# Differential attention: the sum of the two maps on GpSimd, and 26 identity products ahead of the first modulation

**Trace summary.** The page is one execution under the profiler, slowest core; times in us unless marked ns, Lnnn a source line. Parts: engine busy times, 40 slices in busy tenths (PEclk is TensorE's granted clock), DMA queues, the critical chain, the costliest instruction groups (busy, mean ns, idle before and its releaser), DMA issues.

```text
span 2450.5 us, 33381 instructions
## 1 busy us (share of the span) xinstructions
PE 2401.6 (98%) x12741; PEld 2009.1 (82%) x12741; DVE 1474.1 (60%) x2518; ACT 1190.1 (49%) x2278; POOL 29.9 (1%) x55
## 2 busy tenths in 40 slices
PE   7999999899999999899999999999999999999999
PEld 5978888678888888788887888878888888888887
DVE  3555564876557445565548676665679844566565
ACT  5553223653247332564336455464556554544643
POOL 1100000000000000000000000000000000000000
PEclk9999999999999999999999999999999999999999
DMA  7413553134530222234531623555555561655654
GB/s 253 104 30 104 167 150 86 44 100 133 157 93 10 87 86 78 69 117 130 146 94 41 193 87 92 193 172 185 161 190 185 185 189 40 217 174 163 197 168 133
DMA packets 165007, 318.80 MB, mean 130 GB/s; under 512 B 10470, under 2 KB 22624, under 8 KB 164336
## 3 DMA queue, kind: packets, MB, share of 16 engines
q1 hardware_dynamic: 161552, 303.67, 40.0%
q0 software_dynamic: 3296, 12.98, 1.9%
HBM read 313.46 MB, written 3.15 MB: 129 GB/s over the span
## 4 chain that ended last, share of the span: by engine, by line
PE 90%; DVE 6%; ACT 2%; issue 2%; DMA 0%; SPq 0%; DVEq 0%; ACTq 0%
PE bank L872 24%; PE bank L874 24%; PE bank L873 24%; PE bank L914 7%; PE bank L1061 5%; PE bank L1023 1%; DVE neg_max L2255 1%; DVE w_low_part L1774 1%; PE bank L1034 1%; PE bank L1189 1%; PE bank L1122 1%; PE bank L1148 0%; PE bank L1040 0%; PE bank L946 0%; PE bank L1037 0%
## 5 line engine op out<-in xcount | busy, mean ns | idle before, releaser
L1774 DVE TENSOR_TENSOR w_low_part<-w_raw,w_high_part 128x1024 fp32r<-128x1024 f32 (+3 forms) x544 | 636.8, 1186 | 510.8 <-ACT w_high_part L1265 508.7
L1265 ACT ACTIVATE w_high_part<-w_raw 128x1024 fp32r<-128x1024 f32 (+3 forms) x544 | 552.3, 1031 | 688.5 <-PE bank L874 688.3
L872 PE MATMUL bank<-w_high_part,h_high 128*128 128x512 f32 (+3 forms) x2128 | 817.1, 384 | 5.9 <-DVE w_low_part L1774 2.1
L874 PE MATMUL bank<-w_high_part,h_low 128*128 128x512 f32 (+3 forms) x2128 | 806.9, 379 | 0.0
L873 PE MATMUL bank<-w_low_part,h_high 128*128 128x512 f32 (+3 forms) x2128 | 806.0, 379 | 0.0
L872 PEld LDWEIGHTS bank<-w_high_part,h_high 128*128 128x128 f32 x2128 | 400.1, 188 | 83.5 <-DVE w_low_part L1774 6.0
L874 PEld LDWEIGHTS bank<-w_high_part,h_low 128*128 128x128 f32 x2128 | 399.9, 188 | 74.7
L873 PEld LDWEIGHTS bank<-w_low_part,h_high 128*128 128x128 f32 x2128 | 400.4, 188 | 71.3 <-issue 0.2
L1590 ACT ACTIVATE stage<-bank,neg_max 128x512 f32<-128x512 f32 (+1 forms) x240 | 147.1, 615 | 123.9 <-DVE neg_max L2255 71.1
L1061 PE MATMUL bank<-v,probs_turned 128*128 128x128 f32 x1280 | 173.9, 276 | 0.0
L914 PEld LDWEIGHTS bank<-ident,stage 128*128 128x128 f32 (+1 forms) x1112 | 127.3, 139 | 51.7 <-issue 38.6
(11 more groups left out here) (315 smaller groups left out, 2491.1 us busy)
## 6 DMA issues: line engine op xcount, KB each, us to landing
w_raw<-in_w_in_dram SPq DMA_DIRECT2D x160, 512.0 KB, 3.6
w_raw<-in_a_w_in_dram SPq DMA_DIRECT2D x96, 512.0 KB, 4.2
w_raw<-in_b_w_in_dram SPq DMA_DIRECT2D x80, 512.0 KB, 4.3
w_raw<-in_w_branch_dram SPq DMA_DIRECT2D x48, 512.0 KB, 3.9
w_raw<-in_w_mod_dram SPq DMA_DIRECT2D x37, 512.0 KB, 4.2
w_raw<-in_a_w_out_dram SPq DMA_DIRECT2D x32, 512.0 KB, 4.6
w_raw<-in_c_w_in_dram SPq DMA_DIRECT2D x32, 512.0 KB, 3.7
w_raw<-in_w_out_dram SPq DMA_DIRECT2D x16, 512.0 KB, 3.9
```

The costliest lines, as they stand in the source:

```text
L872: pe.matmul(o, high, wh, start=(k == 0), stop=False)
L874: mm = pe.matmul(o, low, wh, start=False, stop=(k == u.kt - 1))
L1265: nc.scalar.activation(WH[:, n % PART_SLOTS, 0:kt, 0:width], raw[:, 0:kt, 0:width], ACT.Copy).then_inc(*S.up("w_high", c))
L1774: v.tensor_tensor(WL[:, s, 0:kt, 0:width], raw[:, 0:kt, 0:width], WH[:, s, 0:kt, 0:width].bitcast(F32), ALU.subtract).then_inc(*S.up("w_lo ...
```

**Timings so far.**

| | before |
|---|---|
| time, median of 3 | 2450.35 us (2450.02 to 2450.39) |
| the profiled execution: its time, its span | 2452.31 us, 2450.5 us |
| TensorE matmul busy | 2401.6 us (98%) |
| VectorE busy | 1474.1 us (60%) |
| ScalarE busy | 1190.1 us (49%) |
| GpSimd busy | 29.9 us (1%), 55 instructions |
| chain that ended last | TensorE 90%, VectorE 6%, ScalarE 2%, issue 2% |

**Computes.**

```python
def diff_attend(q, k, v, lam):
    s = jnp.einsum('bqhmd,bkhmd->bhmqk', q * (DIFF_HD ** -0.5), k)
    p = jax.nn.softmax(s.astype(jnp.float32), axis=-1)
    a = (p[:, :, 0] - lam * p[:, :, 1]).astype(v.dtype)
    return jnp.einsum('bhqk,bkhd->bqhd', a, v)
...
    silu_c = jax.nn.silu(c)
    silu_cc = jax.nn.silu(c_ctx)
    for l in range(DEPTH):
        mod_lat = silu_c @ w_mod[l] + b_mod[l]
        mod_ctx = silu_cc @ w_mod[l] + b_mod[l]
...
        x, ctx = hybrid_layer(...)
```

**Modification.** In `combine`, VectorE formed the ratio -lam * sum0 / sum1 and then, in one instruction with two inputs, stage = spare * ratio + stage. Now GpSimd forms -lam * sum0 (`map_weight`), one item ahead; VectorE forms 1 / sum1 and scales the second map in place by both factors (`map_scaled`); GpSimd adds the two maps (`maps_mixed`), which is what TensorE waits for before it turns them. ScalarE's write of the second map waits for the sum of two items before. `head_norm` on ScalarE waits for the last sum. In front of the first modulation ride TensorE makes 26 products of the identity with itself, 128 x 128, into a bank whose result nobody reads.

```diff
--- before.py
+++ after.py
@@ -49,6 +49,7 @@
 RAW_SLOTS = 5
 PART_SLOTS = 4
 KT = 2
+WARM_UP = 26
 FIRST_LANDING = (7, 11, 8, 12, 5, 9, 6, 10, 0, 1, 2, 3, 4, 8, 12, 11, 0, 1, 2, 3, 4)
 
 
@@ -711,6 +712,24 @@
             def rows(name, src, at, count, which):
                 load(ROWS[at:at + count, which, :], src, "rows_landed")
 
+            def mix_maps(l, qt):
+
+                def weight(n, t, h):
+                    pool.wait_ge(*S.emptied(("s", l, 1, t, h, 0)))
+                    nc.gpsimd.tensor_scalar(CC[:, n % 4, 1:2], LS[:, t % 2, 0, h:h + 1], NLAM[:, l:l + 1], None,
+                                            ALU.mult).then_inc(*S.up("map_weight", (l, t, h)))
+
+                todo = items(l, 1, qt)
+                weight(0, *todo[0])
+                for n, (t, h) in enumerate(todo):
+                    nk = P * len(key_tiles(t))
+                    p0, p1 = stage(n)[:, 0:nk], spare(n)[:, 0:nk]
+                    if n + 1 < len(todo):
+                        weight(n + 1, *todo[n + 1])
+                    pool.wait_ge(*S.at("map_scaled", (l, t, h)))
+                    nc.gpsimd.tensor_tensor(p0, p0, p1, ALU.add).then_inc(*S.up("maps_mixed", (l, t, h)))
+                    S.same("probs", (l, 1, t, h), "maps_mixed")
+
             def load_window(l, qt):
 
                 for t in qt:
@@ -746,6 +765,7 @@
                 for j in range(2):
                     pool.wait_ge(*S.emptied((("t", 0, 0, j), t)))
             load(acc_spill, ACC[:, :, :].rearrange("p t d -> p (t d)"), "acc_saved")
+            mix_maps(0, ALL_TILES)
             for m in range(2):
                 pool.wait_ge(*S.filled(("s", 0, 1, ALL_TILES[-1], DH - 1, m)))
             pool.wait_ge(S.sem("acc_saved"), 16)
@@ -757,6 +777,7 @@
                 x = dram["ctx"] if t in CTX_TILES else dram["x"]
                 load(X[:, t, :], x[0, P * (t % 2):P * (t % 2) + P, :], f"x{t}_back")
 
+            mix_maps(1, LAT_TILES)
             load_window(1, LAT_TILES)
             for h in (SH - 2, SH - 1):
                 pool.wait_ge(*S.filled(("s", 1, 2, LAT_TILES[-1], h, 0)))
@@ -923,6 +944,8 @@
                 pe.wait_ge(S.sem("cond_landed"), 32)
                 pe.wait_ge(S.sem("ident_landed"), 16)
                 turn("cond", [(ROWS[0:2 * KD, 2, :], 0)])
+                for _ in range(WARM_UP):
+                    pe.matmul(banks[POOL["wide"][3]][:, 0:P], IDENT[:, :], IDENT[:, :], start=True, stop=True)
 
             def small():
                 pass
@@ -1585,7 +1608,11 @@
                             act.wait_ge(*S.filled(("pt", l, r, *todo[i - ring])))
                         for m in range(MAPS[r]):
                             key = ("s", l, r, t, h, m)
-                            dst = probs_at(r, i) if m == 0 else take_spare()
+                            dst = probs_at(r, i) if m == 0 else spare(i)
+                            if m and i < 2:
+                                act.wait_ge(*S.nth("spare_read", spares[0]))
+                            elif m:
+                                act.wait_ge(*S.at("maps_mixed", (l, *todo[i - 2])))
                             act.wait_ge(*S.at("neg_max", key))
                             nc.scalar.activation(dst[:, 0:nk], ps(key)[:, 0:nk], ACT.Exp, bias=NM[:, i % 8, m:m + 1],
                                                  scale=-1.0 if r == 2 else 1.0,
@@ -1617,6 +1644,7 @@
 
             def head_norm(l, qt):
                 load_table(ACT.Sqrt)
+                act.wait_ge(*S.at("maps_mixed", (l, qt[-1], DH - 1)))
                 act.wait_ge(*S.at("head_variance", l))
                 nc.scalar.activation(STAT[:, 1, 8 * qt[0]:32], STAT[:, 1, 8 * qt[0]:32],
                                      ACT.Sqrt).then_inc(*S.up("head_deviation", l))
@@ -2277,13 +2305,9 @@
                 dve.wait_ge(*S.emptied(("s", l, 1, t, h, 1)))
                 dve.wait_ge(*S.emptied(("s", l, 1, t, h, 0)))
                 link(v.reciprocal(c[:, 0:1], LS[:, t % 2, 1, h:h + 1]))
-                link(v.scalar_tensor_tensor(out=c[:, 1:2], in0=LS[:, t % 2, 0, h:h + 1],
-                                            scalar=NLAM[:, l:l + 1], in1=c[:, 0:1], op0=ALU.mult, op1=ALU.mult))
-                p0 = stage(n)[:, 0:nk]
-                v.scalar_tensor_tensor(out=p0, in0=spare(spares[0])[:, 0:nk], scalar=c[:, 1:2], in1=p0,
-                                       op0=ALU.mult, op1=ALU.add).then_inc(*S.up("spare_read", ("p1", l, t, h)))
-                S.same("probs", (l, 1, t, h), "spare_read")
-                spares[0] += 1
+                dve.wait_ge(*S.at("map_weight", (l, t, h)))
+                p1 = spare(n)[:, 0:nk]
+                v.tensor_scalar(p1, p1, c[:, 0:1], c[:, 1:2], ALU.mult, ALU.mult).then_inc(*S.up("map_scaled", (l, t, h)))
 
             def outputs(l, r, t, g):
                 n = GROUP[r]
```

**Predicted.** VectorE was taken to set the pace in the second branch's attention, TensorE to be the limit around it. Savings of 5.5 (layer 0), 1 (layer 1) and 1 (identity products) sum to 7.5 us off 2450.35: 2443 us, range 2437 to 2451.

**Effect.** The kernel needs nearly the same time, 0.33% less.

| | before | after |
|---|---|---|
| median of 6 runs each | 2450.28 us (2449.85 to 2450.39) | 2442.04 us (2441.68 to 2442.32) |
| ratio | | 0.9967, 95% interval 0.9956 to 0.9977 |
| the profiled execution: its time, its span | 2452.31 us, 2450.5 us | 2441.74 us, 2439.9 us |

The change makes the kernel 8.2 us faster (0.33%). The two profiles lie 10.6 us apart, because the profiled execution of before is 2 us above the median of its kernel; a comparison of the two traces alone reads too much into the change.

A forecast was written before the change was run, and what follows sets the result against it.

The forecast's parts named there:

- Step 1: Second branch's attention, layers 0 and 1: TensorE, the limit around it, can give back only its idle time, 8.2 and 2.2 us.
- the first reading: Second branch's attention: VectorE sets the pace, busy 57.64 of 60.00 us in layer 0 and 34.11 of 37.00 in layer 1.
- Step 2: Second branch's attention: of TensorE's idle time the change saves 5.5 of 8.2 us in layer 0, 1 of 2.2 in layer 1.
- Step 3: VectorE per latent item: weight gone (0.22 us), two-map product made a scaling (0.27 less), about 0.49 us freed; context items somewhat less.
- Step 4: Sum on GpSimd: TensorE turns an item three items later, so a 512-key add under about 1.3 us should be ready.
- The way to slower: GpSimd's add and handshakes outlast 2.3 us or hold up VectorE's reads: 48 items cost 0.3 us each, about 2465 us; slower 0.13.
- Step 5: Start of the kernel: identity products fill a wait for first weights and speed later riders; 3.4 us possible, 1 us counted.

**Why the prediction was right: VectorE's freed time closes TensorE's gaps.**

The prediction said 2443 us, 7.5 us less than before; measured were 2442.04 us, 8.2 us less. **The cause of the gain is the sum on GpSimd: alone, without the identity products, it gives 2442.32 against 2450.20 us, 7.9 us.** The traces divide them into 6.0 us in layer 0 and 1.9 us in layer 1, from the first to the last score of the stage. The mechanism is VectorE's time per item. That is shown for layer 1, where VectorE was given back all that the change frees: the stage took its old 49.1 us, once 0.88 us are taken off by which a weight split had to wait for GpSimd's add; up to that split the scores agree within 0.05 us as they are. For layer 0 two runs point the same way without closing the sum. With VectorE forming the ratio itself again, 3.5 us of the gain were lost (2445.50 us); with useless small operations behind the scaling, 1.7 us (2443.71 us). No run of these kernels lies in the range of the changed kernel's runs (2441.68 to 2442.32 us).

Where the keys are 256, TensorE's time follows VectorE's. From the fifth score to the 17th, twelve items, TensorE took 19.1 us with VectorE at 1.51 us per item (before), 17.6 at 1.38 (ratio on VectorE), 16.9 at 1.31 (small useless operations) and 16.6 after the change, where VectorE would need 1.18 but mostly waits for TensorE. Where the keys are 512 there is a small rest: with the ratio on VectorE and with the small useless operations an item takes VectorE the same 2.04 to 2.05 us, and yet layer 1 takes 47.9 us in the former and 47.6 in the latter. In the former TensorE waits for the sum itself, 1.9 us in six waits over both layers. So the hand-over over GpSimd has a price of its own, of some tenths of a microsecond, and no gain of its own shows.

**Step 1, TensorE can give back only its idle time: right.** It was idle for 8.2 and 2.2 us in the two stages, and the gain of 7.9 us stays under that. Of VectorE's time some 0.46 us are freed per item of 512 keys (from 2.31 us, start to start, to 1.85), yet TensorE goes on at 2.37 us per item as before. So the first reading, that VectorE sets the pace in both stages, was too broad: for plain items of 512 keys TensorE does, and in the window of layer 1 before the change it was the busier of the two (34.82 against 34.11 us). TensorE wins where VectorE had fallen behind it. In layer 0 that is 2.5 us over twelve items of 256 keys, 2.3 us over the five items from the 17th to the 22nd score, where a weight split and an output come on top, and 1.2 us over the last ten. VectorE's timeline after the change, one item of 512 keys while it is the one that is behind:

```profile
470.82 1.28 DVE L2283 TENSOR_REDUCE neg_max<-bank 128x1 f32<-128x512 f32 x2
472.02 0.15 DVE L2307 RECIPROCAL map_ratio<-row_sums 128x1 f32<-128x1 f32 x1
472.21 0.55 DVE L2310 TENSOR_SCALAR stage<-stage,map_ratio 128x512 f32<-128x512 f32 x1
472.67 1.28 DVE L2283 TENSOR_REDUCE neg_max<-bank 128x1 f32<-128x512 f32 x2
```

From 470.82 to 472.67 are 1.85 us. In the trace before the same stretch ran from 478.44 to 480.75.

**Step 2, 5.5 us in layer 0 and 1 us in layer 1: the first near, the second half of it.** Measured were 6.0 and 1.9 us by the traces, and putting only layer 1 back costs 2.2 us in the median (2444.24 us). What the estimate missed in layer 1 is that the 2.2 us of idle time in the window of before came from an execution in which TensorE was granted half its clock (1.2 of 2.4 GHz) from 1292 to 1295 us, behind two waits of TensorE of 0.92 and 0.76 us within 2.5 us, so that slow matmuls filled part of its gaps. A trace of the same code without it has 3.1 us of idle time for the same 239 matmuls, and 1.3 us are left after the change.

**Step 3, a freed 0.49 us per item from 0.22 + 0.27: right in size, wrong in its parts.** A scaling of 128x512 elements by two factors takes 0.55 us (30 of 32; 0.586 in the mean, with the two of 1.17), not the 0.48 of the scaling that the price was taken from, which is of the same size. From start to start, the scaling takes 0.46 us where the product took 0.66, which frees 0.20 us instead of 0.27; the small operation that forms the ratio took 0.26 instead of 0.22.

**Step 4, GpSimd's add is ready if it takes less than about 1.3 us: right, with little to spare.** It takes 1.27 us and follows the weight (0.40 us). TensorE waited for it once for 0.5 us in the stage of layer 0, and its pace of 2.37 us per item did not change. That one wait is not the add's length: a weight split on VectorE, begun 0.35 us earlier, held up GpSimd's weight (1.02 us instead of 0.28 to 0.49), and the add began late. The Trainium skill (GPSIMD Engine Reference, Engine selection) puts two-input operations on GpSimd at about twice VectorE's time; measured is 1.27 against 0.75 us, 1.7 times, which beats the 1.5 us worked out from that page. How long an add may be was not tested by itself; with the ratio formed on VectorE, one that was held up to 2.18 us made TensorE wait 0.8 us. The way to slower, the add outlasting an item of 2.3 us or holding up VectorE's reads, cost nothing that shows: weight and add fill 1.7 us of an item, and the only VectorE operations that an add held up are the last scalings of the two stages; neither was followed by a wait of TensorE for the sum.

**Step 5, the identity products save 1 us: too much.** In the medians they are worth 0.3 us at most with the sum on GpSimd (2442.32 to 2442.04) and nothing without it (2450.20 to 2450.28). Their trace does look like a gain, with the first projection at 36.34 instead of 38.70 us. But the execution that the trace of before shows was 2 us above its own median, as were the two others in which the first projection came at 38.60 us; and one of these had the 26 products and no other change: riders that took 0.61 us took 1.00 again at 15.7 us and 1.03 from there to 33. The clock does fall back behind the products, as feared, in the trace after the change with a granted clock of 0.76 from 15 to 20 us and 0.55 from 20 to 25, behind three groups of riders that had each waited 0.74 us for weights; and when it was held up by more products the median did not move (2442.17 us). What stays open is how the start runs in the executions without products of which no trace was kept; their times say that it is usually as early as with them.

The sum thus came out near for two errors that cancel: 1.4 us too little for the sum on GpSimd (6.5 for 7.9 us), 0.7 to 1 us too much for the products.

**What to carry to other kernels.**

Read a stage by the idle time of the engine that is the limit around it: moving work off the second busiest engine can give back that and no more, and most of it where extra work (an output, a weight split) falls on that engine in a burst. Count room by start-to-start distances, not by durations, as neighbours overlap; a pad of 0.21 us was worth 0.13. When work goes to GpSimd, look on both engines for operations that take longer than their like: that is where one waits for the other. And before a difference between two single traces is put down to a change, compare each traced execution with the median of its kernel: here 2 of 10.6 us were the execution's.

**What was not expected of the hardware.**

- GpSimd's add holds up a VectorE operation that reads two tensors in SBUF: 0.78 us instead of 0.21 for 128x1, 2.10 instead of 1.22 us for the weight split. The Trainium skill (SBUF — State Buffer, Who interferes with whom) says that a VectorE operation with two SBUF inputs contends with a GpSimd operation that reads SBUF, and calls the ports that they share an exclusive lock; these rows agree. Where the split began first, it was GpSimd that waited: in the changed kernel the weight took 1.02 and 1.48 us instead of 0.28 to 0.49, and with the ratio on VectorE an add took 2.18 us instead of 1.27. The reciprocal (0.15 us) and the maximum of the identity (0.28 us) keep their times beside an add.
- The scaling does not keep its time beside an add, though it reads only one tensor. The last one of each stage begins while the add of the item before runs, and takes 1.17 us instead of 0.55; it ends 0.28 us behind that add. From the trace of after:

```profile
498.65 1.30 POOL L730 TENSOR_TENSOR stage<-stage 128x512 f32<-128x512 f32 x1
...
499.06 1.17 DVE L2310 TENSOR_SCALAR stage<-stage,map_ratio 128x512 f32<-128x512 f32 x1
```

- The operation that reads two factors per row is slower than that with one: 0.55 against 0.49 us for 128x512 and 0.41 against 0.35 for 128x256 (the shorter times are those of the kernel that forms the ratio on VectorE).
- The clock in the first 35 us differs between executions of the same start: with the 26 products in front, it first fell to half (1.2 GHz) at 15.8, 17.3, 17.6, 18.5, 19.0 and 24.8 us in six traces. In the one whose riders had more products in front of them it did not fall there at all.
